# Column sums of a modulation folded on VectorE, and the second product of a blockwise inversion spread over both partition halves

**Profile.** One profiled execution on the slowest core, in us unless ns is written; L12 is line 12 of the kernel. 1 busy time (PEld: TensorE's weight loads), 2 busy tenths in 40 slices (PEclk: granted clock), 3 DMA queues, 4 the chain that ended last, 5 costly groups with the idle time before them and its releaser, 6 DMA issues.

```text
span 1088.2 us, 21087 instructions
## 1 busy us (share of the span) xinstructions
PE 1021.2 (94%) x9117; PEld 848.6 (78%) x9130; DVE 469.6 (43%) x710; ACT 479.3 (44%) x722; POOL 413.9 (38%) x331
## 2 busy tenths in 40 slices
PE   8999999999999999999899999999999999966665
PEld 6799889998998998789789999998878755533332
DVE  4042431111115679652567877877533452111103
ACT  6445344556457676565155444343654321210012
POOL 1889876889995232691100000000665100000000
PEclk9999999999999999999999999999999999988889
DMA  9855556555553444000279897978546989999995
GB/s 352 287 165 192 193 166 183 192 175 192 193 193 117 131 177 146 3 4 4 79 270 325 313 343 277 329 259 283 204 156 226 419 316 420 420 421 420 421 419 213
DMA packets 104867, 261.16 MB, mean 240 GB/s; under 512 B 6432, under 2 KB 61088, under 8 KB 91472
## 3 DMA queue, kind: packets, MB, share of 16 engines
q1 hardware_dynamic: 99424, 249.78, 62.4%
q10 hardware_dynamic: 5360, 10.17, 2.8%
HBM read 258.88 MB, written 1.05 MB: 239 GB/s over the span
## 4 chain that ended last, share of the span: by engine, by line
PE 76%; DMA 12%; DVE 5%; issue 2%; ACT 2%; SPq 2%; POOL 1%; ACTq 0%; DVEq 0%; POOLq 0%
PE ps L2086 19%; PE ps L2088 18%; PE ps L2087 18%; DMA ring<-in_w_expert_down 9%; DMA arena<-in_w_expert_down 2%; PE ps L2949 2%; PE ps L2527 2%; SPq L586 1%; POOL wlo L612 1%; PE ps L2853 1%; PE ps L2515 1%; PE ps L2880 1%; PE ps L2307 1%; PE ps L2891 1%; PE ps L2567 1%
## 5 line engine op out<-in xcount | busy, mean ns | idle before, releaser
L612 POOL TENSOR_TENSOR wlo<-raw,whi 128x512 fp32r<-128x512 f32 x288 | 368.3, 1321 | 406.5 <-DVE diag L1222 243.1
L2086 PE MATMUL ps<-Hh,whi 128*128 128x256 f32 x832 | 237.2, 285 | 1.6 <-DVE Hl L1745 1.6
L2087 PE MATMUL ps<-Hl,whi 128*128 128x256 f32 x832 | 235.4, 283 | 0.0
L2088 PE MATMUL ps<-Hh,wlo 128*128 128x256 f32 x832 | 235.4, 283 | 0.0
L699 ACT ACTIVATE whi<-raw 128x2048 fp32r<-128x2048 f32 x114 | 215.5, 1909 | 25.5 <-PE ps L2088 20.4
L2086 PEld LDWEIGHTS ps<-Hh,whi 128*128 128x128 f32 x832 | 159.7, 192 | 1.5 <-issue 1.0
L2087 PEld LDWEIGHTS ps<-Hl,whi 128*128 128x128 f32 x832 | 159.6, 192 | 0.9 <-issue 0.2
L2088 PEld LDWEIGHTS ps<-Hh,wlo 128*128 128x128 f32 x832 | 159.6, 192 | 0.0
L2086 PE MATMUL ps<-whi,Fh 128*128 128x512 f32 x256 | 100.2, 391 | 0.0
L2087 PE MATMUL ps<-wlo,Fh 128*128 128x512 f32 x256 | 99.8, 390 | 0.0
L2088 PE MATMUL ps<-whi,Fl 128*128 128x512 f32 x256 | 99.7, 389 | 0.0
(11 more groups left out here) (420 smaller groups left out, 1748.4 us busy)
## 6 DMA issues: line engine op xcount, KB each, us to landing
raw<-in_ffn_w SPq DMA_DIRECT2D x64, 1024.0 KB, 5.2
arena<-in_w_ada SPq DMA_DIRECT2D x24, 1024.0 KB, 7.0
ring<-in_w_expert_up SPq DMA_DIRECT2D x19, 1024.0 KB, 26.3
ring<-in_w_expert_gate SPq DMA_DIRECT2D x18, 1024.0 KB, 21.9
ring<-in_w_expert_down SPq DMA_DIRECT2D x17, 1024.0 KB, 25.8
raw<-in_sgu_w_in SPq DMA_DIRECT2D x16, 1024.0 KB, 7.8
raw<-in_rwkv_w_rkv SPq DMA_DIRECT2D x12, 1024.0 KB, 5.0
arena<-in_w_expert_up SPq DMA_DIRECT2D x11, 1024.0 KB, 25.5
```

Of the source, the lines that this page charges most:

```text
L612: ins = pool.tensor_tensor(wlo[n % RING][:, at], raw[n % RING][:, at], whi[n % RING][:, at].bitcast(F32), ALU.subtract)
L2086: pe.matmul(o, sh, mh, start=start, stop=False, skip_group_check=True)
L2087: pe.matmul(o, sh, ml, start=False, stop=False, skip_group_check=True)
L2088: return pe.matmul(o, sl, mh, start=False, stop=stop, skip_group_check=True)
```

**Old kernel.**

| | us |
|---|---|
| median of 3 runs | 1090.72 |
| lowest to highest | 1090.68 to 1092.61 |
| the profiled execution, its own time | 1090.02 |
| its span in the profile | 1088.2 |
| TensorE busy in the span | 1021.2 (94%) |
| VectorE busy | 469.6 (43%) |
| ScalarE busy | 479.3 (44%) |
| GpSimd busy | 413.9 (38%) |

**Computes.**

```python
# RWKV-7 mixer: a recurrence over tokens, which the kernel computes in chunks of 64 tokens
def step(S, inp):
    r_t, w_t, k_t, v_t, kk_t, kka_t = inp
    sa = jnp.einsum('bhvk,bhk->bhv', S, -kk_t)
    S = (S * w_t[:, :, None, :] + sa[..., None] * kka_t[:, :, None, :]
         + v_t[..., None] * k_t[:, :, None, :])
    return S, jnp.einsum('bhvk,bhk->bhv', S, r_t)

def _squared_relu_mlp(h, w1, w2):                     # the feed-forward part
    return jnp.square(jax.nn.relu(h @ w1)) @ w2

# second block: the modulation, a vector-matrix product 1024 -> 6 * 1024
c_act = jax.nn.silu(c)
mod = jnp.matmul(c_act, w_ada[l]) + b_ada[l]
sh_m, sc_m, gt_m, sh_f, sc_f, gt_f = jnp.split(mod, N_MOD, axis=-1)
h = modulate(rmsnorm(x, norm_mix_g[l]), sh_m, sc_m)   # h * (1 + scale) + shift
```

**Change tried.** The 128x128 products by a column of ones go away. In rounds 3 to 6 VectorE now transposes quarters of the summed rows in 32x32 blocks into a scratch buffer and sums along the free dimension, two folds to a round; what is left to sum over the four groups of 32 partitions takes four products for each half of the modulation, after rounds 5 and 6. In the inversion the second product also lands on alternating partition halves, now in four banks (2 to 5); the first one keeps banks 0 and 1 for every unit and so waits until ScalarE has copied the unit before it. VectorE's one addition for a unit becomes three (in the last level two become four). The order of the units on TensorE and ScalarE changes with it, and the products after the inversion wait for all its units.

```diff
+    put("residue32", (np.arange(P)[:, None] % 32 == np.arange(32)[None, :]) * 1.0)
...
+                def fold(m, q):                                        # VectorE
+                    rows, blocks, sums = folded_part(m, q)
+                    dve.wait_ge(sem("ada_used"), 3 + KT * (m + 1))
+                    do(dve.transpose(blocks, rows))
+                    settle()
+                    dve.tensor_reduce(sums, own[0][:, 512 * q:512 * (q + 1)].rearrange("p (b i) -> p b i", i=32), AX.X,
+                                      ALU.add).then_inc(sem("folded"), 1)
+                FOLDS = {3: (0, 0), 4: (0, 2), 5: (1, 0), 6: (1, 2)}
                 def round_of_ffn1(r):
...
                     ada(r, 0)
+                    if r in FOLDS:
+                        fold(*FOLDS[r])
                     squared(r, 1)
                     low(following)
                     ada(r, 1)
+                    if r in FOLDS:
+                        fold(FOLDS[r][0], FOLDS[r][1] + 1)
...
-            def ada_products(columns, last):                           # TensorE
-                for j in columns:
-                    section, k = j // KT, j % KT
-                    rows = modulation_rows(section)
-                    rows = rows.rearrange("p (j k) -> p k j" if section >= 3 else "p (k j) -> p k j", k=KT)[:, k, :]
-                    ins = pe.matmul(ps[:, 7 - j // (3 * KT), j:j + 1], rows, cc("ones")[:, 0:1], start=True, stop=True)
+            def modulation_columns(m):
+                pe.wait_ge(sem("folded"), 4 * (m + 1))
+                for c in range(4):
+                    ins = pe.matmul(ps[32 * c:32 * (c + 1), 7 - m, 3 * KT * m:3 * KT * m + 2 * KT].rearrange("p (s k) -> p s k", s=2),
+                                    cc("residue32"), fold_sums[m][:, :, :, c], start=True, stop=True)
+                ins.then_inc(sem("ada_mm"), 1)
...
-                    step(3, range(2 * KT))
...
-                    step(6, range(3 * KT, 5 * KT))
+                    with pe.Fori(1, 5) as i:
+                        step(i)
+                    step(5)
+                    modulation_columns(0)
+                    step(6)
+                    modulation_columns(1)
                     step(7)
...
                     def q_part(i):                                     # TensorE, inversion
+                        if lv > 1 or i > 0:
+                            pe.wait_ge(sem("invQ"), 4 * (lv - 1) + i)
...
-                            ins = pe.matmul(ps[to, i % 2 if n // 2 % 2 == 0 else 4 + i % 2, at], r_level[lv][rows, i // 2, h, :],
+                            ins = pe.matmul(ps[to, n // 2 % 2, at], r_level[lv][rows, i // 2, h, :],
                                             blocks(r_Y[rows, i // 2, h, :], lv, 1), start=True, stop=True)
                     def y_part(i):
...
-                            ins = pe.matmul(ps[rows, 2 + i % 2, at], r_X[rows, i // 2, h, :],
+                            to = slice(CH, 2 * CH) if (n + n // 2) % 2 else slice(0, CH)
+                            ins = pe.matmul(ps[to, 2 + i % 2 + 2 * (n // 2 % 2), at], r_X[rows, i // 2, h, :],
                                             r_Q[rows, i, n // 2, :], start=True, stop=True)
...
                     q_part(0)
-                    q_part(1)
-                    other(0)
-                    y_part(0)
-                    q_part(2)
-                    y_part(1)
-                    other(1)
-                    q_part(3)
-                    y_part(2)
-                    other(2)
-                    y_part(3)
-                    other(3)
+                    for i in range(4):
+                        other(i)
+                        if i < 3:
+                            q_part(i + 1)
+                        y_part(i)
...
-                        for rows in ((slice(0, P),) if lv < 5 else (slice(0, CH // 2), slice(CH, 3 * CH // 2))):   # VectorE
-                            y = blocks(r_Y[rows, t, g::2, :], lv, 1)
-                            ins = dve.tensor_tensor(y, packed(2 + g, lv)[rows], y, ALU.add)
+                        for rows in ((slice(0, P),) if lv < 5 else (low_half, high_half)):
+                            y = blocks(r_Y[rows, t, g::4, :], lv, 1)
+                            dve.tensor_tensor(y, packed(2 + g, lv)[rows, 0::2], y, ALU.add)
+                        for rows, other in ((low_half, high_half), (high_half, low_half)):
+                            y = blocks(r_Y[rows, t, g + 2::4, :], lv, 1)
+                            ins = dve.tensor_tensor(y, packed(4 + g, lv)[other, 1::2], y, ALU.add)
...
-                        pe.wait_ge(sem("invY"), 18 + 2 * t)
+                        pe.wait_ge(sem("invY"), 20)
```

More of the change, by code:

```diff
@@ L80 @@
 CONSTS = [("ident", 128), ("ones", 128), ("strict_lower", 64), ("strict_upper", 64),
-          ("incl_upper", 64), ("unused", 64), ("pair_upper", 64), ("level_lower", 5 * 64), ("ident64", 64),
-          ("not_chunk_start", 256), ("head16", 62), ("descending", 8)]
+          ("incl_upper", 64), ("pair_upper", 64), ("level_lower", 5 * 64), ("ident64", 64),
+          ("not_chunk_start", 256), ("head16", 62), ("descending", 8), ("residue32", 32)]
 CST, NCST = {}, 0
@@ L319, in build, with folded_part @@
         gates = slot(10).rearrange("p (m d) -> p m d", m=2)
+        fold_sums = [small[:, 384 + 64 * m:448 + 64 * m].rearrange("p (s k c) -> p s k c", s=2, k=KT) for m in range(2)]
+        def folded_part(m, q):
+            sums = fold_sums[m][:, q // 2, 4 * (q % 2):4 * (q % 2) + 4, :].rearrange("p k c -> p (k c)")
+            blocks = own[0][:, 512 * q:512 * (q + 1)].rearrange("p (b i) -> p b i", i=32)
+            rows = macc[:, SLOT * m + D * (q // 2):SLOT * m + D * (q // 2 + 1)]
+            if m == 0:
+                return rows[:, 512 * (q % 2):512 * (q % 2 + 1)].rearrange("p (b j) -> p b j", j=32), blocks, sums
+            rows = rows.rearrange("p (c j k) -> p k c j", c=4, k=KT)[:, 4 * (q % 2):4 * (q % 2) + 4, :, :]
+            return rows, blocks.rearrange("p (k c) i -> p k c i", c=4), sums
         finrow_first, finrow = arena[:, 11 * SLOT:11 * SLOT + D], slot(10)[:, 0:D]
@@ L660, in _ @@
             v_mean = gst[:, 0:32]
-            pool.wait_ge(sem("v_sum"), 1)
+            pool.wait_ge(sem("sums_made"), 2)
             pool.tensor_scalar(v_mean, v_mean, 1.0 / HD, None, ALU.mult).then_inc(sem("v_parts"), 1)
@@ L914, in rwkv @@
                 k_copies(3)
-                act.wait_ge(sem("cum_excl"), 1)
+                act.wait_ge(sem("sums_made"), 1)
                 act.activation(slot(5), slot(5), ACT.Exp, scale=-KAPPA).then_inc(sem("decay"), 1)
@@ L967, in product_q @@
                     src, other_half = (ps[:, bank, 0:8 * CH // 2].rearrange("p (h s) -> p h s", h=8)
-                                       for bank in (i % 2, 4 + i % 2))
+                                       for bank in (0, 1))
                     act.activation(r_Q[:, i, 0::2, :], src[:, 0::2, :], ACT.Copy)
@@ L1006, in rwkv @@
                 for lv, other in ((1, turned_kt), (2, turned_at), (3, gate), (4, bonus_part), (5, turned_U)):
-                    product_q(lv, 0)
-                    product_q(lv, 1)
-                    other(0)
-                    product_q(lv, 2)
-                    other(1)
-                    product_q(lv, 3)
-                    other(2)
-                    other(3)
+                    for i in range(4):
+                        product_q(lv, i)
+                        other(i)
                 for b in range(8):
@@ L1468, in rwkv @@
                 settle()
-                dve.tensor_tensor(slot(5), slot(6), slot(5), ALU.subtract).then_inc(sem("cum_excl"), 1)
+                dve.tensor_tensor(slot(5), slot(6), slot(5), ALU.subtract).then_inc(sem("sums_made"), 1)
                 weight_low(MIX + 5)
@@ L1597, in beside @@
                         if i == 3:
-                            ins.then_inc(sem("v_sum"), 1)
+                            ins.then_inc(sem("sums_made"), 1)
                 settle()
@@ L1603, in y_part @@
                         dve.wait_ge(sem("invY_mm"), 4 * (lv - 1) + i + 1)
-                        for rows in ((slice(0, P),) if lv < 5 else (slice(0, CH // 2), slice(CH, 3 * CH // 2))):
-                            y = blocks(r_Y[rows, t, g::2, :], lv, 1)
-                            ins = dve.tensor_tensor(y, packed(2 + g, lv)[rows], y, ALU.add)
+                        low_half, high_half = ((slice(0, CH), slice(CH, 2 * CH)) if lv < 5 else
+                                               (slice(0, CH // 2), slice(CH, 3 * CH // 2)))
+                        for rows in ((slice(0, P),) if lv < 5 else (low_half, high_half)):
[4 more added lines that the diff above has]
+                            ins = dve.tensor_tensor(y, packed(4 + g, lv)[other, 1::2], y, ALU.add)
                         ins.then_inc(sem("invY"), 1)
@@ L2269, in ffn, with step @@
```

(28 more changed lines are left out.)

**Estimate beforehand.** TensorE was taken to bound the kernel in the inversion and in rounds 3 to 6 of the second feed-forward part. 9 - 0.5 + 5.3, about 14 us, gave 1077 us, 8 times in 10 between 1071 and 1084.

**After the run.** The edit saved 1.1% of the run time.

| | us |
|---|---|
| before, median (4 runs) | 1090.70 |
| after, median of 4 runs | 1077.99 |
| lowest to highest after | 1077.24 to 1080.63 |
| ratio | 0.9888, 95% interval 0.9876 to 0.9900 |
| the profiled execution after, its span | 1077.55, 1075.8 |

What follows compares the result with a forecast made beforehand.

Steps and rivals of the forecast that it cites:

- The products by a column of ones stand on the path: Second feed-forward part, rounds 3 and 6: eight groups on the chain of waits, replaced by two; TensorE gains about 9 us.
- VectorE has just room for the folds: Rounds 3 to 6: two folds a round, 2.8 us, barely fit 2.94 us of idle time; 0.5 us allowed.
- The second product reaches the pace of the first: Inversion: 32 instructions of the second product go from 1.02 to 0.56 us; 20 units save 9.2 us.
- An inversion unit keeps 0.3 of those 0.46 us: Inversion: waits for ScalarE's copies and split VectorE additions leave 6 us in all, less 0.7 us for the later start.
- The later start behind the inversion: Products behind the inversion start later, which costs 0.7 us of the inversion's gain.
- The gain reaches the end: Behind the changed parts: work, expert transfers included, starts when buffers come free, so about 14 us should reach the end.
- The other side: Inversion units become serial chains, 0.4 us longer; strided folds take twice as long, delaying weights; near 1094 us, slower 0.03.

**Why the prediction was right, and which term was mis-sized.**

The forecast was 1077 us and the kernel took 1077.99, faster by 12.7 us instead of 14. The main cause of the gain is the column sums: they made the second feed-forward part, which TensorE bounds, 9.6 us shorter (182.38 to 172.80 us), and with that part of the change alone the same stretch took 172.81 us and the kernel 1081.92 us (before: 1090.05 in the same comparison).

- **The products by a column of ones stand on the path: right.** About 10.2 us of them, 10.5 with the disturbed matmul behind each group, were to go, and two groups of 0.7 us to come. The 16 columns cost 3.65 us in round 3 and about 7.4 us in round 6, by the length of those rounds against 22.42 us for a plain one. The two new groups took 0.26 us each, not 0.7, so the net gain was a little larger: 9.6 us instead of 8.5.
- **VectorE has just room for the folds: right.** Two folds were to take 2.8 us of 2.94 us of idle time. The plain ones fit and left 0.26 us; the strided ones took 1.18 us instead of 0.71 for the transpose and left nothing, and TensorE waited for a fold once, 0.48 us. The allowance was 0.5 us.
- **The second product reaches the pace of the first: right.** It fell from 1.02 to 0.56 us for 32 weight loads.
- **An inversion unit keeps 0.3 of those 0.46 us, 5.3 us in all after the later start of the products behind: the mis-sized term.** The inversion became 1.7 us shorter (46.56 to 44.87 us). With that part alone the kernel took 1088.57 us, a ratio of 0.9983 (0.9965 to 1.0001), and its inversion was only 0.5 us shorter. The sum was 9.2 us for the faster products, less 3.2 us for the waits for ScalarE's copies and the longer additions, less 0.7 us for the later start. TensorE's busy time did fall by 7.8 us, the waits for the copies took 1.3 us, and the later start took 0.6 us. What ate the rest is a term that the sum did not have: TensorE's supply of instructions, 4.2 us more than before. With the products on four quadrants 64 loads and products took 0.56 us, by which pace 256 would take about 2.2 us (an estimate); the 16 KB blocks, 256 instructions each, came one about every 3.7 us. Stops where the program waits for nothing grew from 0.27 to 4.5 us. They lie multiples of 256 instructions apart and ended 1.2 to 1.5 us after a block had landed, and level 5, which has three of the five, became longer (10.93 to 12.60 us).
- **What shows the supply as the cause.** Taking 8.8 us of copies from ScalarE shortened the stretch to the last of these stops by 0.9 us at most. Cutting TensorE's instructions in level 5, with its work and every wait kept, shortened that level from 12.60 to 10.79 us; the same cut in the kernel before gained nothing (10.93 to 11.11 us). So the supply is shown for level 5. For the 1.5 us of such stops in levels 1 and 2 it rests on the same multiples of 256 and the same distance to a block; no cut of instructions was tried there.
- **The later start behind the inversion: right.** 0.7 us was allowed; TensorE's idle time before those products, while VectorE ends its last additions, grew from 0.73 to 1.31 us.
- **The gain reaches the end: right.** The stretches between the inversion, the feed-forward part and the router kept their lengths within 0.1 us, and router and experts lost nothing (224.43 to 223.17 us).
- **The other side, a unit as a serial chain of TensorE, ScalarE and VectorE, and strided folds that run twice as long: seen in part, and small.** The inversion as a whole became no longer, and the waits for ScalarE came to 1.3 us; the strided folds ran about 1.3 times as long (1.87 us for transpose and reduction instead of 1.40), and TensorE waited for none of the weights.

The error of 3.6 us in the inversion was partly covered by 1.1 us more from the sums and 1.3 us from router and experts. The last is luck: the change does not touch that part, and its length ranged from 222.9 to 226.5 us over the kernels of this study.

**What to carry to other kernels.**

A product that sums over partitions with one column did not cost what its one column suggests: here four of them took 0.79 us, 1.79 us with weights read with a stride, and four with 16 columns on 32 columns of weights took 0.26 us. Folding on an engine with idle time is worth it as long as the fold's real shape, stride included, fits into that idle time (1.18 us, not 0.71, here). Before speeding up a run of small matmuls, count its instructions: here a block of 256 instructions came about every 3.7 us, while 64 took 0.56 us to run, and fewer, wider products shortened one level by 1.8 us. Compare the stages of two traces from landmark to landmark; the total hides a gain in one stage behind what happens in another.

**What was not expected of the hardware.**

- The supply of instructions bounded TensorE in a dense stretch of small products: 16 KB blocks landed about every 3.7 us, and stops of 0.46 to 1.47 us came inside groups of products, at multiples of 256 instructions, each ending 1.2 to 1.5 us after a block had landed.
- A half-clock stretch (granted clock 0.50) followed about 2 us of idle TensorE in the router of some profiles and not in others. Where it covered the router's products, the transfers behind them went out 18.2 us instead of 15.8 us after its start.
- Transposing 128x512 in 32x32 blocks on VectorE took 0.71 us from contiguous rows and 1.14 to 1.18 us from rows read with a stride of eight elements.
